# A diffusion layer with mixture of experts: when the modulation products wait for their rows, and where the rows are copied

**Profile.** The page is one execution under the profiler, slowest core; times in us unless marked ns, Lnnn a source line. Parts: engine busy times, 40 slices in busy tenths (PEclk is TensorE's granted clock), DMA queues, the critical chain, the costliest instruction groups (busy, mean ns, idle before and its releaser), DMA issues.

```text
span 1126.9 us, 13875 instructions
## 1 busy us (share of the span) xinstructions
PE 1050.7 (93%) x4890; PEld 842.8 (75%) x4890; DVE 909.8 (81%) x877; ACT 640.3 (57%) x582; POOL 254.2 (23%) x212
## 2 busy tenths in 40 slices
PE   4799898798999899989999999999999999999966
PEld 2486576486888788887888888888888888888842
DVE  2565687878979734768999999999999999999937
ACT  5646677661112211245777767677776767777714
POOL 0020142123322100011451322323132232313210
PEclk9999898899999999989999999999999999999979
DMA  9801112122664633269999999999999999999549
GB/s 327 272 19 43 37 38 76 38 76 74 200 211 149 262 113 113 94 213 421 426 407 389 374 383 379 377 385 378 377 389 379 384 385 378 380 397 383 198 164 397
DMA packets 73869, 295.38 MB, mean 262 GB/s; under 512 B 12679, under 2 KB 47591, under 8 KB 61544
## 3 DMA queue, kind: packets, MB, share of 16 engines
q1 hardware_dynamic: 64024, 277.54, 65.2%
q0 software_dynamic: 9504, 16.80, 3.9%
q10 hardware_dynamic: 304, 0.57, 0.1%
HBM read 283.33 MB, written 29.36 MB: 277 GB/s over the span
## 4 chain that ended last, share of the span: by engine, by line
PE 78%; DVE 7%; DMA 6%; ACT 3%; issue 3%; SPq 1%; POOL 1%; POOLq 0%; DVEq 0%; ACTq 0%
PE main L758 12%; PE main L759 12%; PE main L760 12%; PE lat L758 11%; PE lat L760 10%; PE lat L759 10%; PE main L1047 3%; PE lat L885 2%; DMA ada_buf<-in_ada_w 1%; PE b L1077 1%; DMA fin_y<-y_d 1%; PE b L930 1%; DMA m_d<-m_row 1%; DMA piece<-in_w_in 1%; DVE rows L1726 1%
## 5 line engine op out<-in xcount | busy, mean ns | idle before, releaser
L1781 DVE TENSOR_TENSOR w_lo<-raw,w_hi 128x2048 fp32r<-128x2048 f32 x192 | 428.7, 2287 | 19.4 <-ACT w_hi L1345 19.4
L1345 ACT ACTIVATE w_hi<-raw 128x2048 fp32r<-128x2048 f32 x192 | 353.5, 1910 | 4.7 <-PE lat L760 4.5
L758 PE MATMUL lat<-w_hi,xT_hi 128*128 128x512 f32 x512 | 206.2, 403 | 2.6 <-DVE xT_lo L2018 2.6
L760 PE MATMUL lat<-w_hi,xT_lo 128*128 128x512 f32 x512 | 200.3, 391 | 0.0
L759 PE MATMUL lat<-w_lo,xT_hi 128*128 128x512 f32 x512 | 199.7, 390 | 0.0
L691 POOL DMA_INDIRECT y_d<-y_e,id_now x32 | 67.6, 2111 | 349.0 <-DVE y_e L2033 347.3
L758 PE MATMUL main<-h_hi,ws_hi 128*128 128x512 f32 x320 | 129.6, 405 | 5.2 <-POOL ws_lo L634 4.5
L759 PE MATMUL main<-h_lo,ws_hi 128*128 128x512 f32 x320 | 125.8, 393 | 0.0
L760 PE MATMUL main<-h_hi,ws_lo 128*128 128x512 f32 x320 | 125.8, 393 | 0.0
L758 PEld LDWEIGHTS lat<-w_hi,xT_hi 128*128 128x128 f32 x512 | 96.6, 189 | 29.1 <-DVE w_lo L1781 7.7
L760 PEld LDWEIGHTS lat<-w_hi,xT_lo 128*128 128x128 f32 x512 | 96.2, 188 | 20.9
(11 more groups left out here) (309 smaller groups left out, 1644.8 us busy)
## 6 DMA issues: line engine op xcount, KB each, us to landing
raw<-in_exp_w_gate SPq DMA_DIRECT2D x32, 2048.0 KB, 15.2
raw<-in_exp_w_up SPq DMA_DIRECT2D x32, 2048.0 KB, 17.3
raw<-in_exp_w_down SPq DMA_DIRECT2D x32, 2048.0 KB, 16.4
piece<-in_ada_w SPq DMA_DIRECT2D x16, 1024.0 KB, 5.3
piece<-in_w_in SPq DMA_DIRECT2D x10, 1024.0 KB, 7.6
ada_buf<-in_ada_w SPq DMA_DIRECT2D x8, 1024.0 KB, 13.1
fin_y<-y_d SPq DMA_DIRECT2D x8, 1024.0 KB, 12.3
x_all<-in_x SPq DMA_DIRECT2D x2, 2048.0 KB, 11.2
```

The lines of the kernel that those rows point to most:

```text
L758: pe.matmul(out_ap, a[0], b[0], start=first, stop=False)
L760: return pe.matmul(out_ap, a[1], b[0], start=False, stop=last)
L1345: act.activation(w_hi[k][:], raw[c.slot][:, UNIT * hf:UNIT * hf + UNIT], ACT.Copy).then_inc(S["hi_done"], 1)
L1781: dve.tensor_tensor(w_lo[k][:], raw[c.slot][:, UNIT * hf:UNIT * hf + UNIT], w_hi[k][:], ALU.subtract)\
```

**Timings so far.**

| | before |
|---|---|
| median of 3 runs | 1130.38 us (1129.17 to 1130.81) |
| the profiled execution: its time | 1128.64 us |
| its span, first to last instruction | 1126.9 us |
| mean granted TensorE clock | 0.976 |
| PE busy | 1050.7 us (93%) |
| DVE (VectorE) busy | 909.8 us (81%) |
| ACT (ScalarE) busy | 640.3 us (57%) |
| POOL (GpSimd) busy | 254.2 us (23%) |

**Task.**

```python
mod = jax.nn.silu(c) @ ada_w + ada_b            # 1024 -> 6 * 1024
sh1, sc1, g1, sh2, sc2, g2 = [m[:, None] for m in jnp.split(mod, 6, axis=-1)]
mod_c = jax.nn.silu(c_ctx) @ ada_w + ada_b
csh1, csc1, cg1, csh2, csc2, cg2 = jnp.split(mod_c, 6, axis=-1)
h_lat = rmsnorm(x, norm1_g) * (1 + sc1) + sh1
h_ctx = rmsnorm(ctx_s, norm1_g) * (1 + csc1) + csh1
xr_l, gr_l, v_l, bgt_l, cgt_l = jnp.split(h_lat @ w_in, splits, axis=-1)
...
return rmsnorm(x + g2 * hier_moe(m_l, ...), final_norm_g)
```

**Change tried.** Odd products wait for the last copied row of the product that used the same bank, two counts less than before. `mod_cols` on VectorE is cut into `mod_rows` (copy both rows of a pair) and `mod_cols` (form the columns), and other units' work stands between them; `turn_mod(1)` on TensorE moves ahead of `turn(4)`.

```diff
--- before.py
+++ after.py
@@ -766,9 +766,10 @@
             def modulation(q):
 
                 pe.wait_ge(ada1_in[q % 5], 16 * (q // 5 + 1))
-                if q >= 2:
+                if q >= 2 and q % 2 == 0:
                     pe.wait_ge(S["mrow_set"], q)
                 if q >= 3 and q % 2:
+                    pe.wait_ge(S["mrow_set"], q - 2)
                     pe.wait_ge(S["mod_set"], q // 2)
                 for part in range(2):
                     for g in range(4):
@@ -814,9 +815,8 @@
             turn(3)
             modulation(2)
             modulation(3)
-            turn(4)
             turn_mod(1)
-            for u in range(5, 8):
+            for u in range(4, 8):
                 turn(u)
             modulation(4)
             modulation(5)
@@ -1478,13 +1478,16 @@
             dve.wait_ge(S["c_turned"], 1)
             dve.tensor_copy(c_cols[:], lat[:, 0, 0:2 * KT]).then_inc(S["c_set"], 1)
 
-            def mod_cols(k):
+            def mod_rows(k):
 
                 for q in (2 * k, 2 * k + 1):
                     dve.wait_ge(S["mv_done"], q + 1)
                     if k and q % 2 == 0:
                         dve.wait_ge(S["mrow_turned"], k)
                     dve.tensor_copy(mod_row[:, q % 2, :], row_bank(q)[:, 0:PIECE]).then_inc(S["mrow_set"], 1)
+
+            def mod_cols(k):
+
                 dve.wait_ge(S["mrow_turned"], k + 1)
                 js = slice(2 * k, 2 * k + 2)
                 mod = (b6, b7)[k % 2][:, PIECE:PIECE + 8].rearrange("p (w j s) -> p w s j", w=2, s=2)
@@ -1533,16 +1536,18 @@
             dve.wait_ge(S["rstd_set"], 1)
             for t in range(4):
                 scale_row(t)
+            mod_rows(0)
             mod_cols(0)
             unit_h(0)
             roots(1)
             dve.wait_ge(S["rstd_set"], 2)
             scale_row(4)
             scale_row(5)
+            mod_rows(1)
+            unit_l(0)
+            unit_l(1)
             mod_cols(1)
             unit_h(2)
-            unit_l(0)
-            unit_l(1)
             unit_l(2)
             unit_h(4)
             unit_l(3)
@@ -1550,6 +1555,7 @@
             unit_h(6)
             unit_l(5)
             unit_l(6)
+            mod_rows(2)
             dve.wait_ge(S["m_hi"], 1)
             dve.tensor_tensor(ws_lo[0][:], tile_weights(0), ws_hi[0][:], ALU.subtract).then_inc(S["m_lo"], 1)
             mod_cols(2)
@@ -1560,9 +1566,10 @@
             unit_l(9)
             unit_l(10)
             roots(2)
+            mod_rows(3)
+            unit_l(11)
             mod_cols(3)
             unit_h(12)
-            unit_l(11)
             unit_l(12)
             unit_h(14)
             unit_l(13)
```

**Forecast.** The prediction took the engines' waits for one another in the first 75 us as the bound. Pairs 1 to 3 gave 8 us, less 1 us for loads and clock: 7 us of 1130.4, so 1123.5 us, range 1120 to 1128.

**Effect.** The edit saved 0.99% of the run time.

| | before | after |
|---|---|---|
| median | 1130.60 us (1129.17 to 1131.63, 4 runs) | 1118.64 us (1118.55 to 1121.16, 4 runs) |
| ratio | | 0.9901, 95% interval 0.9883 to 0.9918 |
| the profiled execution's span | 1126.9 us | 1116.8 us |
| mean granted TensorE clock | 0.976 | 0.974 |

The change takes 1.0% off the time, some 11 us by the ratio. The forecast had the direction right and the size wrong: 7 us, with a range that ended at 1120 us.

What follows compares the result with a forecast made beforehand.

Steps and rivals of the forecast that it cites:

- The main cause: First 75 us: odd products wait for VectorE's copy of the even product's rows though writing the other bank; 8 us together.
- a lead won in the first 75 us is carried to the end: After the first 75 us: a fixed order of work, so a start x us earlier should end x us earlier.
- Pair 1: Product 3 about 1 us earlier, and a 1 us turn no longer ahead of its rows: 1.5 to 1.9 us.
- Pair 2: Wait of 4.51 us ahead of product 5: some 3.6 us gained, modulation values near 41 us instead of 46.1.
- Pair 3: Product 7's 3.43 us wait and half-clock matmuls go, but VectorE first needs the context rows' statistics: 2.5 to 3 us.
- The microsecond taken off for the loads and the clock: 1 us off: loads fill DMA until about 50 us, products 4 to 7 may meet their data; full clock unproven.
- the first term: The sum's pair 1 part: product 3 about 1 us earlier and a turn out of the way, 1.5 to 1.9 us.
- The chain: The gain followed through the engines' order over pairs 1, 2 and 3: together 8 us, less 1 us.
- The way to the other side: VectorE waits for pair 2's products ahead of the weight split, delaying following units: about 1132 us; chance of slower 0.03.

**Why the forecast had the direction right and the size too small.**

**The main cause, which the forecast named.** Two products of shift and scale form a pair, whose rows are copied by VectorE and then turned by TensorE; the shift of a pair is the first thing that VectorE forms of them. TensorE's odd products waited for a copy on VectorE that they did not need, and for two of the pairs that copy stood behind other work (a weight split, the context's statistics). The Trainium skill, in "PSUM — Partial Sum Buffer", section "PSUM bank collisions raise a hardware error", asks software to guard PSUM by bank; a product that writes the other bank is free by that rule. No run here shows what a collision would do. With the change VectorE formed the last pair's shift at 50.48 us instead of 61.62, and the time fell by 1.0%, about 11 us. With only the waits of the odd products narrowed, the shift came 7.0 us earlier (ratio of times 0.9953, 95% interval 0.9934 to 0.9972); with only VectorE's row copies and TensorE's turn moved ahead, 4.6 us (0.9959, 0.9945 to 0.9974). The sum, 11.6 us, is nearly the whole. By the shift the waits are the larger half; by the times the two cannot be told apart.

**Right for the whole change: a lead won in the first 75 us is carried to the end.** The first convolution row came 10.9 us earlier, and the profiled span was 10.1 us shorter.

**Pair 1: the size nearly right, and by luck.** The shift of the first changed pair of products came 2.15 us earlier, where I had 1.5 to 1.9: 1 us for an earlier product and the rest for a turn of other rows that no longer stands ahead. The product did start 0.95 us earlier. The turn's place was worth only about 0.2 us: the pair's own turn began 0.36 us behind the second row's copy before, and 0.16 us after. The other 0.9 us come from the product itself, which took 1.07 us instead of 1.94, TensorE being at full rate in that execution. In the kernel with product 7's old wait put back, which is the same up to there, it took 1.94 us and the lead was 1.15 us.

**Pair 2: too small.** I gave it 3.6 us beyond pair 1 and put its shift near 41 us. It came at 39.29, 4.6 us beyond pair 1. Both rows were ready when VectorE came to copy them at 37.09, where it had copied the first at 41.66 and then waited 2.09 us for product 5 and 1.47 us for the turn. The turn now ran beside the weight split, and the shift came directly behind the split. Products 4 and 5 also took 2.95 us for both where they had taken 1.94 us each, because TensorE reached its full rate at about 35.6 us.

**Pair 3: the term that failed.** I gave it 2.5 to 3 us, on the ground that VectorE first needs the statistics of the context rows. It was worth 4.4 us (11.14 minus 6.78). The ground was right: VectorE's two copies still stood behind the reciprocal, at 48.44 us. But I counted only the idle time and the half rate, and not what else had been queued on TensorE behind product 7: twelve matmuls of the main tile, ahead of the turn of the rows. These are the rows of the kernel before, of VectorE and of TensorE:

```profile
54.17 0.17 DVE L1504 RECIPROCAL rstd<-std 128x2 f32<-128x2 f32 x1 [3.32 <-ACT std L1178]
...
60.63 0.95 PE L787 MATMUL b<-sel,mod_row 128*128 128x2 f32 x8
```

The order was statistics, copy, product 7, twelve matmuls, turn, and it took 7.45 us from the reciprocal to the shift at 61.62. After, the product and the matmuls ran from 44.26 to 48.16, while the statistics were made, and from the reciprocal to the shift it took 2.0 us. That wins 5.4 us. Putting back product 7's old wait alone shows how much of it is the queue: from the reciprocal to the shift it took 5.9 us again, 3.9 of them product 7 and the twelve matmuls at full rate, and the shift moved from 50.48 to 54.31 us and the median by 6.4 us. The remaining 1.5 us are the half rate behind the idle wait of the kernel before. One microsecond was lost on the other side: the statistics came 9.15 us behind pair 2's shift instead of 8.10, because ScalarE now had to wait 0.95 us for the context load, which landed at 45.74.

**The microsecond taken off for the loads and the clock: about the right size, for another load.** I feared that products 4 to 7 would meet their own data. None did; only product 3 waited for its load, 0.96 us, and that was already in the first term. The load that came to bound the stretch was the context's, and its microsecond is already inside the 4.4 us of pair 3. The clock came up earlier than before, not later: its granted share was 0.50 from 30.2 to 35.6 us and 0.98 from 35.6 to 40, while the kernel before ran its product 5 at half rate as late as 42.18 us.

The chain was right, then, and the sizes were too small: 2.15 + 4.63 + 4.36 = 11.1 us, the context load's microsecond taken off, against 8 less 1. The largest error is the queue behind product 7.

**How large the clock's part was.** With filler matmuls keeping TensorE busy ahead of product 7 in the kernel before, that product took 1.07 us instead of 1.34 and the shift came 1.9 us earlier, about 1.6 us of it behind product 7; the time did not fall (ratio 1.0015). That agrees with the 1.5 us above. So the half rate is part of pair 3's term, and not the main cause. For pair 2 its part was not isolated.

**The way to the other side did not happen.** I named a stop of VectorE for both products of pair 2 ahead of the weight split. The two copies ran together at 37.09 us without a wait, and the split at 38.14 waited only 0.30 us, for ScalarE.

**What stays open.** The whole time follows the shift of the last pair only within some microseconds. With only the orders changed 4.6 us at the shift were 4.6 us by the ratio of times; with only the waits changed 7.0 were 5.3; with product 7's old wait put back into the changed kernel 7.3 were 4.9 (0.9957); with fillers in the kernel before 1.9 were none (1.7 us slower by the ratio). The last section shows one place where two profiled runs lose such a lead, behind the idle wait ahead of the experts. Whether that explains the medians was not measured.

**What to carry to other kernels.**

When a wait ahead of an instruction goes, list everything that stands behind that instruction on its engine, up to the next mark that matters. What then runs under the wait that remains counts with its full duration, and not only the idle time. A copy or a small hand-over between engines is worth moving ahead of a large instruction of the same engine, and its wait is worth making as narrow as the buffer demands. Look also for the transfer that will bound the stretch next: here the context load, which nothing had waited for.

**What the runs showed of the hardware that I had not expected.**

**The recorded clock at the start is not to be trusted; durations are.** Busy time of the engines in stretches of the kernel before (x us busy and count for PE, PEld, DVE, ACT, POOL, then the granted clock, DMA share, GB/s):

```profile
42.20:44.10 1.90, 1.90 (x17) 0.69 (x17) 0.00 (x0) 0.00 (x0) 0.00 (x0) 1.00 1.01 385
...
47.40:48.40 1.00, 1.00 (x17) 0.42 (x17) 0.90 (x2) 1.00 (x2) 0.00 (x0) 1.00 1.09 347
...
56.00:57.00 1.00, 1.00 (x6) 0.84 (x3) 0.42 (x1) 0.56 (x1) 0.00 (x0) 0.50 0.00 0
```

A modulation product took 1.94 us at 42.18 and 1.07 us at 47.33, with a granted clock of 1.00 in both stretches; the instructions behind them started 1.86 and 1.00 us later, so the difference is not one of modelled ends alone. In the changed kernel the record shows 0.50 (1.2 GHz) from 30.2 to 35.6 us, and the transposes there take as long as they did before in the same part of the kernel, where the record shows 1.00. The record seems to begin with the first change that it sees, at 55 us in the kernel before. The Trainium skill, in "TensorE: Matmul & The Clock Gate", section "Part 1: The HAM clock gate", states that the array is at half rate by default and that activity releases it. By that rule TensorE's first work belongs at half rate, and the traces agree by durations: the turn of pair 0's rows took 1.71 us at about 20.9 us in both kernels, where the same turn took 1.02 us at 37.99 in the changed one.

**The same expert blocks take different times behind an idle wait.** From the first block's turn of tokens to the second's it takes 14.6 us in the kernel before (503.21 to 517.83) and 15.7 us after (490.56 to 506.30). With the new orders alone it was 19.1 us:

```profile
500.27 1.97 PE L1046 MATMUL main<-ident,x_e 128*128 128x128 f32 x8 [0.74 <-DMA x_e<-m_d,tok_now]
519.40 1.05 PE L1046 MATMUL main<-ident,x_e 128*128 128x128 f32 x8
```

The work of the block is the same. The turn of tokens at its head took 1.97 us here, and 1.16 us in the kernel before and in the changed one. In the run with fillers it took 1.97 us too, and the block 18.8 us (499.33 to 518.13). The granted clock over the stretch from 484 to 560 us was 0.82 in the run with only the orders changed, and 0.93 in the kernel before:

```profile
484.00:560.00 76.00, 70.58 (x318) 60.83 (x317) 56.71 (x73) 41.37 (x31) 19.85 (x14) 0.82 0.88 356
```

The same stretch of the kernel before:

```profile
484.00:560.00 76.00, 69.74 (x359) 59.87 (x360) 62.60 (x86) 47.27 (x36) 19.11 (x14) 0.93 0.91 367
```

The two stretches do not hold quite the same work, since one run is ahead of the other. This profiled run was 4.6 us ahead at the end of the changed stretch, 2.9 us ahead at the first turn, and 1.6 us behind from the second turn on, so that its span, 1128.5 us, is longer than that of the kernel before; it was also the slowest of that kernel's nine runs. The run with fillers lost its lead at the same place: 3.9 us ahead at the first turn, 0.3 us behind at the second. One span alone does not measure a change of a few microseconds in this kernel. A mark at the end of the changed stretch does so better, though TensorE's rate in the profiled execution can move a mark too, by 1 us at pair 1.
